# A two-layer-block transformer kernel: each core's context window narrowed from 224 to 222 columns

**Trace summary.** How to read it: one execution, slowest core, us unless ns; L and a number is a source line. 1 busy time by engine, 2 the same in 40 slices (tenths; PEclk the granted TensorE clock), 3 DMA queues, 4 the chain that set the end, 5 groups by cost and what they waited for, 6 DMA issues and landing times.

```text
span 861.0 us, 14115 instructions; the slowest of 8 cores (851.5 to 861.0 us)
## 1 busy us (share of the span) xinstructions
PE 820.4 (95%) x5492; PEld 700.1 (81%) x5492; DVE 556.6 (65%) x999; ACT 443.4 (52%) x839; POOL 11.3 (1%) x18
## 2 busy tenths in 40 slices
PE   5999999999999999999999999789999999999997
PEld 5867778789989899999999988588999999953332
DVE  5635654769657698999888776258888877631001
ACT  6752322667645466654665644277676665431220
POOL 0100110000000000000000000000000000000000
PEclk9998999999999999999999999889999999999999
DMA  9816710345665256777777477518998767699995
GB/s 270 262 46 149 136 49 25 100 151 170 186 187 171 69 164 178 217 216 212 213 215 209 126 186 215 177 45 262 330 331 296 229 232 223 220 308 346 314 340 204
DMA packets 53330, 171.85 MB, mean 200 GB/s; under 512 B 6880, under 2 KB 12976, under 8 KB 53264
## 3 DMA queue, kind: packets, MB, share of 16 engines
q1 hardware_dynamic: 52208, 167.59, 63.3%
q0 software_dynamic: 1056, 3.36, 2.7%
HBM read 168.29 MB, written 2.64 MB: 199 GB/s over the span
## 4 chain that ended last, share of the span: by engine, by line
PE 72%; DVE 9%; DMA 7%; ACT 6%; issue 3%; SPq 2%; DVEq 0%; ACTq 0%
PE ps L743 26%; PE ps L745 12%; PE ps L849 7%; PE ps L735 3%; DMA glu_rows<-glu 3%; PE ps L737 3%; PE ps L736 3%; PE ps L811 2%; PE ps L812 2%; PE ps L813 2%; DVE w_lo L1992 2%; DMA raw_more<-in_weights 2%; ACT w_hi L1480 2%; DMA h_past<-in_x_past 2%; PE ps L1047 1%
## 5 line engine op out<-in xcount | busy, mean ns | idle before, releaser
L1992 DVE TENSOR_TENSOR w_lo<-raw,w_hi 128x1024 fp32r<-128x1024 f32 x177 | 214.6, 1219 | 19.4 <-ACT w_hi L1480 19.2
L1480 ACT ACTIVATE w_hi<-raw 128x1024 fp32r<-128x1024 f32 x177 | 184.5, 1050 | 58.2 <-PE ps L813 29.2
L743 PE MATMUL ps<-h_x,w_hi 128*128 128x448 f32 (+1 forms) x624 | 195.5, 377 | 4.9 <-DVE h_x L2506 3.8
L745 PE MATMUL ps<-h_x,w_lo 128*128 128x224 f32 (+1 forms) x624 | 163.4, 262 | 0.0
L743 PE MATMUL ps<-a_x,w_hi 128*128 128x448 f32 x448 | 142.3, 377 | 0.6 <-DVE a_x L2025 0.6
L743 PEld LDWEIGHTS ps<-h_x,w_hi 128*128 128x128 f32 x624 | 118.6, 190 | 13.0 <-issue 4.0
L745 PEld LDWEIGHTS ps<-h_x,w_lo 128*128 128x128 f32 x624 | 120.7, 193 | 0.0
L745 PE MATMUL ps<-a_x,w_lo 128*128 128x224 f32 x448 | 117.9, 263 | 0.0
L743 PE MATMUL ps<-mid_x,w_hi 128*128 128x384 f32 x352 | 102.7, 365 | 2.0 <-DVE mid_x L2025 2.0
L743 PEld LDWEIGHTS ps<-a_x,w_hi 128*128 128x128 f32 x448 | 83.9, 187 | 8.6 <-issue 1.2
L745 PE MATMUL ps<-mid_x,w_lo 128*128 128x192 f32 x352 | 88.5, 251 | 0.0
(11 more groups left out here) (306 smaller groups left out, 1187.5 us busy)
## 6 DMA issues: line engine op xcount, KB each, us to landing
raw<-in_weights SPq DMA_DIRECT2D x195, 512.0 KB, 5.1
raw_more<-in_weights SPq DMA_DIRECT2D x52, 512.0 KB, 8.6
raw_last<-in_weights SPq DMA_DIRECT2D x30, 512.0 KB, 15.4
raw_token<-in_weights SPq DMA_DIRECT2D x20, 512.0 KB, 16.4
raw_hidden<-in_weights SPq DMA_DIRECT2D x8, 512.0 KB, 11.3
rep<-glu_rows SPq DMA_DIRECT2D x28, 99.5 KB, 3.5
band_bias<-bias_rows POOLq DMA_DIRECT2D x1, 1536.0 KB, 18.6
h_past<-in_x_past SPq DMA_DIRECT2D x2, 576.0 KB, 13.9
```

Source lines behind the costliest of these rows:

```text
L743: mm(ps[:, o % 4, 0:2 * n].rearrange("p (a n) -> p a n", a=2), w_hi[:, t % RING, s], both(k), start=first, stop=False, skip_group_check=True)
L745: return mm(ps[:, o % 4, 0:n], w_lo[:, t % RING, s], x_hi[:, k, c0:c0 + n], start=False, stop=last, skip_group_check=True)
L1480: A_(w_hi[:, u % RING, :], raw_tile(u), ACT.Copy).then_inc(w_hi_ready, 1)
L1992: V.tensor_tensor(w_lo[:, u % RING, :], raw_tile(u), f32(w_hi[:, u % RING, :]), ALU.subtract)\
```

**Old kernel.**

| | us |
|---|---|
| median of the runs (lowest, highest) | 862.52 (860.11, 862.54) |
| the profiled execution's own time | 862.79 |
| its span on the slowest core (core 7) | 861.0 |
| spans of the eight cores | 851.5 to 861.0 |
| TensorE busy on core 7 | 820.4 (95%) |
| VectorE, ScalarE busy | 556.6 (65%), 443.4 (52%) |

**Reference program.**

```python
def conformer_conv(x, w_pw1, b_pw1, w_dw, b_dw, ln_g, ln_b, w_pw2, b_pw2):
    a = jax.nn.glu(x @ w_pw1 + b_pw1, axis=-1)
    y = lax.conv_general_dilated(
        a, w_dw[:, None, :].astype(a.dtype), window_strides=(1,),
        padding=((CONV_WIDTH - 1, 0),),            # CONV_WIDTH = 31
        dimension_numbers=('NWC', 'WIO', 'NWC'),
        feature_group_count=D_MODEL) + b_dw
    y = jax.nn.silu(layernorm(y, ln_g, ln_b))
    return y @ w_pw2 + b_pw2
```

**Change tried.**

`WIN` is no longer rounded up: it is 222. A second number, `WIN_AT` = 224, keeps the sizes of the areas in SBUF, so that nothing else moves. `W0` goes from 288 to 290, the part of the window ahead of the last 128 columns from 96 to 94 rows in the forgetting attention, and `X_ROWS` from 112 to 111 in the cross attention. Rows that are packed (`h`, `h_x`, `xq`, `gr` ...) now start every 888 bytes and not every 896. The past columns that are loaded beside the window grow from 288 to 290.

The row of `glu` stays 224 long, with two zero columns behind the 222. The zero of the 32 taps is now the last one, so that the reads of `rep` start at column 0 and not at column 1.

```diff
-WIN = -(-(MID + CONV - 1) // 32) * 32
+WIN = MID + CONV - 1
+WIN_AT = -(-WIN // 32) * 32
...
-FIRST_TAP = PAST - SHIFTS * TAPS_A_SHIFT + 1
+FIRST_TAP = 0
+GLU_ROW = SHIFTS * TAPS_A_SHIFT + MID
...
-        MIX = KC * WIN * 4
+        MIX = KC * WIN_AT * 4
...
-                state[0] = o + 4 * int(np.prod(shape[1:]))
+                state[0] = o + -(-4 * int(np.prod(shape[1:])) // 32) * 32
...
-        glu, o = place("glu", [P, KC, WIN], F32, hh_at)
-        rep, _ = place("rep", [P, 2, SHIFTS, REP_AT], F32, hh_at + MIX)
+        glu, o = place("glu", [P, KC, GLU_ROW], F32, hh_at)
+        GLU = 4 * KC * GLU_ROW
+        rep, _ = place("rep", [P, 2, SHIFTS, REP_AT], F32, hh_at + GLU)
...
-        glu_dram = nc.dram_tensor("glu_rows", (KC, P, WIN), F32, kind="Internal").ap()
+        glu_dram = nc.dram_tensor("glu_rows", (KC, P, GLU_ROW), F32, kind="Internal").ap()
...
-                                 bass.AP(glu_dram.tensor, m * P * WIN + FIRST_TAP + TAPS_A_SHIFT * s,
-                                         [[WIN, QUAD], [QUAD * WIN, SHIFTS], [1, REP]])).then_inc(rep_in[m % 2], 16)
+                                 bass.AP(glu_dram.tensor, m * P * GLU_ROW + FIRST_TAP + TAPS_A_SHIFT * s,
+                                         [[GLU_ROW, QUAD], [QUAD * GLU_ROW, SHIFTS], [1, REP]])).then_inc(rep_in[m % 2], 16)
...
-                me.link(V.scalar_tensor_tensor(glu[:, m, :], tmp[:, 0, 0:WIN], v_("conv_b_pw1_2", m), tmp[:, 2, 0:WIN],
+                if m == 0:
+                    me.link(V.memset(glu[:, :, WIN:GLU_ROW], 0.0))
+                me.link(V.scalar_tensor_tensor(glu[:, m, 0:WIN], tmp[:, 0, 0:WIN], v_("conv_b_pw1_2", m), tmp[:, 2, 0:WIN],
                                                ALU.add, ALU.mult))
-                V.tensor_tensor(glu[:, m, :], glu[:, m, :], inside_win[:], ALU.mult).then_inc(glu_ready, 1)
+                V.tensor_tensor(glu[:, m, 0:WIN], glu[:, m, 0:WIN], inside_win[:], ALU.mult).then_inc(glu_ready, 1)
...
-    padded_taps = np.concatenate([np.zeros((1, D), np.float32), w["conv_w_dw_2"][0]])
+    padded_taps = np.concatenate([w["conv_w_dw_2"][0], np.zeros((1, D), np.float32)])
```

More of the change, by code:

```diff
@@ L398, in build @@
         f_pt = a1("f_pt", [P, 2, BANK])
-        GLA_RAW = AREA - 4 * (2 * WIN + 2 * CTX)
-        assert 4 * (4 * WIN + 4 * CTX + 5 * BANK) <= GLA_RAW
+        GLA_RAW = AREA - 4 * (2 * WIN_AT + 2 * CTX)
+        assert 4 * (4 * WIN_AT + 4 * CTX + 5 * BANK) <= GLA_RAW
         gq_raw, o = place("gq_raw", [P, 2, WIN], F32, area1 + GLA_RAW)
-        gk_raw, _ = place("gk_raw", [P, 2, CTX], F32, o + 4 * 2 * WIN)
+        gk_raw, _ = place("gk_raw", [P, 2, CTX], F32, o + 4 * 2 * WIN_AT)
         a2 = area(area2, AREA - 4 * CTX)
@@ L410, in build @@
         f_o = a2("f_o", [P, 2, BANK])
-        sel, sel_at = place("sel", [P, FOX_HEADS, P], F32, area1 + 4 * (4 * WIN + 4 * CTX))
+        sel, sel_at = place("sel", [P, FOX_HEADS, P], F32, area1 + 4 * (4 * WIN_AT + 4 * CTX))
         h_past, past_at = place("h_past", [P, KC, W0], F32, sel_at + 4 * FOX_HEADS * P)
@@ L423, in build @@
         state = a1("state", [P, 2, NCH, P])
-        gla_size = 4 * (2 * WIN + 2 * 2 * P + 2 * CTX + 2 * TB * P + 2 * NCH * P)
+        gla_size = 4 * (2 * WIN_AT + 2 * 2 * P + 2 * CTX + 2 * TB * P + 2 * NCH * P)
         a2 = area(area2, AREA - 4 * CTX)
@@ L438, in build @@
         x_p = a1("x_p", [P, 3, BANK])
-        xq_size = 4 * (KC * WIN + KC * MEM)
+        xq_size = 4 * (KC * WIN_AT + KC * MEM)
         mem_f, _ = place("mem_f", [P, KC, MEM], F32, area1 + AREA - 4 * KC * MEM)
@@ L446, in build @@
         rstd_mem, _ = place("rstd_mem", [P, MEM], F32, tmp_at + 2 * CTX * 4)
-        taps = [place(f"taps{i}", [P, KC // 2, SHIFTS * TAPS_A_SHIFT, QUAD], F32, at + 4 * 16 * WIN)[0]
+        taps = [place(f"taps{i}", [P, KC // 2, SHIFTS * TAPS_A_SHIFT, QUAD], F32, at + 4 * 16 * WIN_AT)[0]
                 for i, at in enumerate((hh_at, hl_at))]
-        glu, o = place("glu", [P, KC, WIN], F32, hh_at)
-        rep, _ = place("rep", [P, 2, SHIFTS, REP_AT], F32, hh_at + MIX)
-        assert MIX + 4 * 2 * SHIFTS * REP_AT <= 4 * 16 * WIN
+        glu, o = place("glu", [P, KC, GLU_ROW], F32, hh_at)
+        GLU = 4 * KC * GLU_ROW
+        rep, _ = place("rep", [P, 2, SHIFTS, REP_AT], F32, hh_at + GLU)
+        assert GLU + 4 * 2 * SHIFTS * REP_AT <= 4 * 16 * WIN_AT
         conv_y, _ = place("conv_y", [P, KC, MID], F32, hl_at + MIX)
-        assert 4 * KC * MID <= MIX and MIX + 4 * KC * MID <= 4 * 16 * WIN
-        assert 4 * 16 * WIN + 4 * KC // 2 * SHIFTS * TAPS_A_SHIFT * QUAD <= MIX + AREA
+        assert 4 * KC * MID <= MIX and MIX + 4 * KC * MID <= 4 * 16 * WIN_AT
+        assert 4 * 16 * WIN_AT + 4 * KC // 2 * SHIFTS * TAPS_A_SHIFT * QUAD <= MIX + AREA
         a1 = area(area1)
```

**Effect.** The edit hardly moved the run time (-0.23%).

The changed kernel takes 860.19 us in the median of 20 runs, the kernel before 862.53 in the median of 20: a ratio of 0.9977 (95% interval 0.9966 to 0.9987), 2.3 us less. The forecast was 861.1 us, inside the 0.3% that I had called no change, and the measured ratio is inside it too.

What follows compares the result with a forecast made beforehand. TensorE's products were taken to set the time in most stages, a DMA chain in the convolution. Terms -1.22 - 0.06 - 0.10 - 0.10 + 0.09 = -1.39 us gave 861.1 us; 8 in 10 for 857 to 866.

Steps and rivals of the forecast that it cites:

- The price of a column: TensorE's two-matmul blocks: 2 columns less save 1.5 to 2.0 ns a block, middle 1.74; -1.22 us over 704 blocks.
- streaming alone: Upper bound for a TensorE block: 2 columns less save 6 column times, 2.5 ns at 2.4 GHz.
- TensorE has no wait in the MLP: Why the whole -1.22 us of the blocks was counted as lying on the path.
- The rival of steps: Block lengths move in steps of many columns, so 222 costs what 224 does: no gain, 862.5 us; chance 0.15.
- The rival of packed rows: 384 blocks reading `h_x` slow down with 888-byte rows; sign turns at 3.6 ns a block; 866.5 or 869 us; chance 0.17.
- Another rhythm: Blocks fall into a rhythm 5.6 ns quicker (857.2 us, chance 0.10) or a slower one (865.0 us, chance 0.06).
- LDWEIGHTS: Skill's rule for TensorE: a 107 ns weight load hides the narrow matmul, only the wide one's 4 columns count; 1.7 ns a block.
- their -0.10 us: 80 blocks of three single 224-column matmuls (L735 to L737): at most 0.20 us saved, taken as -0.10.
- VectorE's price: VectorE operations: 1.06 ns a column, from 392 ns at 224 and 358 at 192; 50 operations by 2.1 ns, -0.10 us.
- its -0.06 us: conv_in: 32 of 128 blocks counted at 1.74 ns, -0.06 us (0 to -0.32), as SP's DMA chain sets the pace.
- the +0.09 us: Start: h_past's 13.42 us landing grows with rows of 290 columns, not 288, by 0.7%: +0.09 us (0 to +0.09).
- The convolution's chain: The convolution's DMA chain has no reason to move; scatter between runs of about 1.5 us either way.

Runs made afterwards that it cites:

- a_after: The changed kernel again, no further edit, beside the kernel before on another chip: ratio 0.9999, mean over cores 854.59 us beside 855.52.
- c_before: The kernel before, unedited, run as an experiment against itself: ratio 0.9977 (0.9952 to 1.0002), mean over cores 854.82 us beside 855.13.
- c_rows_224: The changed kernel with rows of `h_x` starting 224 columns (896 bytes) apart, 222 used: ratio 0.9995 to the kernel before, mean over cores 853.31 us beside 855.13.
- b_zero_first: The changed kernel with the zero tap first again, glu behind two zeros and `rep` read from column 1: ratio 1.0005 to the kernel before.
- d_win_224: The change with the window back at 224 columns, zero tap still last, glu rows 226 columns (904 bytes): ratio 1.0054 to the kernel before.
- d_pitch_256: Window of 224 and glu rows of 226 columns, zero tap last, rows starting 256 columns (1024 bytes) apart in DRAM: ratio 0.9998 to the kernel before.

**Why the prediction was right, and where it wasn't.**

**The total.** Forecast -1.39 us, measured -2.3 on the slowest core and about -0.9 in the mean over cores (a_after). The sign and the range held, but a range from 857 to 866 us takes in no change at all, so that says little. Nor is 2.3 a confirmation: c_before shows the same ratio without an edit. What the change is worth is nearer to the 0.76 us that are gone between mix_out and conv_in, about half of the forecast. That the number came out close is in part luck.

**The price of a column failed.** The step was "2 columns 1.5 to 2.0 ns; the middle is 1.74", taken as a straight line over 32 columns and charged on all 704 blocks. In mlp_up1 the price is 0 (313.3 and 313.3), in mlp_up0 it is -1.7 ns, a loss; in mix_out, x_out and both mlp_down stages 1.7 ns, a gain. Over the tiles of mix_out, x_out and the MLP this makes 8 x 13 + 8 x 13 + 16 x 13 + 16 x 13 - 16 x 13 ns: -0.42 us, against 640 x 1.74 = -1.11 forecast for them. With x_q's -0.03 the blocks gave under half of the -1.22. In the change mlp_up0 alone is outside the bounds, below the lower one. But "streaming alone" isn't an upper bound at all: from `a_x` the two columns from 222 to 220 save 6.7 ns, and rows left 224 apart save 3.4 or 6.7 ns in mlp_down at 222, where the bound was 2.5.

**A wait that was left out.** A third of what was missing came back from a place I had not looked at, the start of mlp_down0. Its longest tile takes 3194 ns in the mean over cores before and 2933 after, -0.26 us. In the kernel before, core 7, TensorE waits there for VectorE's `h_x`; in the changed kernel, core 4, the list of waits has none there:

```profile
PE ps L743 <- DVE h_x L2440: 0.2, 1, 0.2
```

"TensorE has no wait in the MLP" was therefore wrong by this one. It isn't a gain by columns: the same tile takes 3746 ns at 220 columns, 3492 at 216 and 3822 at 208, and at 220 columns, core 0, the wait for `h_x` is 0.8 us. At 220 mlp_up0 is 0.84 us shorter than before, so mlp_down0 starts that much sooner; at 222 it is 0.18 us longer. That the wait grows with an earlier end of mlp_up0 fits these figures; no run tried it alone.

**The rival of steps was half true.** `a_x` in mlp_up1 behaves as it said, and the widths 220, 216 and 208 show the stairs. I gave it 0.15 and applied it to all blocks or none. It holds for one operand.

**The rival of packed rows had the mechanism and missed the sign.** Packing at 888 bytes costs 1.7 to 5.0 ns a block of mlp_down against 896 (c_rows_224: 313.3 or 310.0, the change 315.0). But the change does not land above 316.7, because the narrower block at a proper distance gains more, up to 6.7 ns. So the packed rows did not make the kernel slower, they took back a good part of what it could have gained: 40.73 - 40.32 and 40.32 - 39.85, 0.88 us in the mean over cores for both mlp_down stages, less 0.13 that mlp_up1 pays. The 3.6 ns at which the sign would turn was never reached. What I had held against this rival was weak: the even lengths of the taps' rows are lengths of rows, which are no price.

**Another rhythm.** The 5.6 ns of ffn_up0 follow neither the kernel nor the core: four cores before and five in c_before, two after, four in a_after, five in b_zero_first. At 222 columns with rows 224 apart the MLP has two rhythms as well, by core. The change itself has one.

**LDWEIGHTS.** 0.10 us lie between L748 and the next L746, as before. The Trainium skill (TensorE: Matmul & The Clock Gate, "LDWEIGHTS" and "Back-to-back issue gap") would have the next load, 107 ns, hide the narrow matmul, so that only the wide one's columns count. Its level doesn't fit: 448 columns, 187 ns, and a load of 107 ns make 294 ns, an estimate, against 313.3. Its slope does: from 224 to 208 columns 32 columns of the wide matmul at 2.4 GHz are 13.3 ns, and 313.3 - 300.0 is 13.3; all 48 columns would be 20.0. But the parts speak against it there too. In the mean over mlp_up1 the distance from the narrow matmul to the next wide one falls from 100.0 ns (before, core 7) to 93.9 (208 columns, core 0), and that from the wide to the narrow one from 213.4 to 206.1: half of the 13.3 ns comes behind the narrow matmul, which should have been hidden. For 2 columns the rule gives 1.7 ns, the size of the gain in x_out and mlp_down, but neither mlp_up1's 0 nor mlp_up0's loss.

**The small terms.** The single matmuls of `WIN` columns ahead of mix_out start 112 ns apart in the median on all cores, in the change as before; their -0.10 us, 0.4 ns each, is too little to show. VectorE's price came from two different operations. One and the same (L2450 before) takes 392 ns at 224 columns, 391 at 222, 387 at 220, 383 at 216 and 375 at 208, medians over the cores: the 1.06 ns a column hold over 16 columns, but these first two gave 1 ns and not 2.1. The tiles of conv_in became longer, 2614 to 2625 ns by the core from 2606 to 2611, so its -0.06 us had the wrong sign. All of these lie within the scatter of the whole. The memset takes 72 ns and sits ahead of the first `glu`, as priced. The start of the chain, h_past, landed in 13.40 us on core 4:

```profile
4.66 13.40 DMA h_past<-in_x_past
```

where core 7 had 13.42. These are two cores of two executions, and this landing scatters: in the mean over eight cores it is 13.24 us before and 12.27 in c_before, the same kernel, and 12.70 and 12.81 in the change and in a_after. So the +0.09 us isn't visible. Nor are the +0.3 that follow from the Trainium skill (DMA: Bandwidth & Descriptors, "How a descriptor splits into AXI transactions") for rows that don't start on 256 bytes: the runs neither show that effect nor rule it out. For the writes of `glu_rows` a row's start does matter (d_win_224 against d_pitch_256). I had counted 0 there because the row keeps its 896 bytes, and that it does is what kept it at 0.

**The convolution's chain** stayed as it was, as said: SP's waits, TensorE's wait and the stretch on the last core (84.2 and 85.8 us) differ by no more than cores and executions of one kernel do. One sentence ahead of the sum was wrong: that stretch does have 224 columns in it, in the blocks of conv_in, as the sum itself says.

**The version to keep.**

222 columns with the rows of `h_x` left 224 apart (c_rows_224). Its blocks in mlp_down are the shortest that were measured for the full window, and from mix_out to conv_in it takes 298.3 and 298.4 us in two executions, against 299.3 for the change and 300.0 for the kernel before. Against the change it is 0.2 us better in the mean over cores on one chip, which is within the error. The time of the slowest core doesn't tell it from the change or from the kernel before, so whoever needs a proof by that number hasn't got one here.

**What to carry to other kernels.**

Don't price two columns by the slope over thirty-two: measure a block at the very width, on several cores, and charge each stage by the operand that it streams, since the distance of its rows can be worth as much as the columns. When columns are cut from a packed operand, cut the work and leave the distance of the rows in SBUF and in DRAM as it was; here that was the better choice in mlp_down and for `glu_rows`. And where the time is the last of eight cores that scatter by 3 us, run the unchanged kernel as an experiment first, and read a gain under 0.3% from the stages first, and from the mean over cores with its error beside it.

**What the runs showed of the hardware that I had not expected.**

- Two-matmul blocks change length in stairs: 313.3, 313.3, 306.7, 306.7, 300.0 ns at 224, 222, 220, 216, 208 columns from `a_x`, in mlp_up1 of the kernel before, the change and the three narrow windows.
- At one width, 222 columns, the same code and a granted clock of 1.00, a block of mlp_down1 takes 310.0 or 313.3 ns with rows 896 bytes apart, 315.0 with 888 and 313.3 or 315.0 with 1024, where there are two by the core; and with 896 the cores that are quick in it are 1.7 ns slower in mlp_up1. A block of x_out takes 310.0, 313.3 or 316.7 ns with rows 896 bytes apart, by the core, in one execution.
- Writes from SBUF to rows that start every 904 bytes in DRAM made SP wait 26.5 to 31.4 us, and 13.1 to 25.8 us with rows every 1024 bytes; the convolution's stretch is 3.5 us longer for it.

What stays open: what sets the stairs and which core takes which rhythm, why x_out takes 316.7 ns on two cores in one execution of the kernel that has 310.0 on all in another, and by which rule a row's start counts. A distance other than 888, 896 and 1024 bytes wasn't run.
